# Taking ten filler products out of TensorE's queue near the end of a decoder layer

## What was changed

The function `fill` and its calls are taken out. Each filler product multiplies a 128x128 matrix of ones with 256 columns of an old weight tile into a PSUM bank that is no longer used.

```diff
-            def fill(n):
-
-                for _ in range(n):
-                    mm(end_bank[1][:, 0:256], ones[:, :], wg2[:, 0, 0:256], start=True, stop=True)
-
             for n in range(SLOTS):
...
                 add_experts(n)
-                if WHOLE - 6 <= n < WHOLE:
-                    fill(1 if n < WHOLE - 1 else 5)
```

## What the kernel has to compute

```python
def block(args):
    xb, eb, gb = args
    a = jnp.einsum('nd,nkd->nk', xb, u_tab[eb])
    return jnp.einsum('nk,nkd->nd', gb * jax.nn.gelu(a, approximate=False), v_tab[eb])
...
    x = x + g2[:, None] * _peer(h2, w_peer_q[l], peer_sub_keys[l], peer_u[l], peer_v[l])
return _rmsnorm(x, final_g)
```

## Baseline

| what | us |
|---|---|
| median of the runs | 369.11 |
| profiled execution, time | 369.08 |
| its span on the slowest core | 367.1 |
| spans of the eight cores | 363.1 to 367.1 |
| PE busy | 267.2 (73%) |
| DVE busy | 233.9 (64%) |
| ACT busy | 150.6 (41%) |
| DMA share of the chain that ended last | 43% |

### Its profile

One profiled execution on the slowest core, in us unless ns is written; L12 is line 12 of the kernel. 1 busy time (PEld: TensorE's weight loads), 2 busy tenths in 40 slices (PEclk: granted clock), 3 DMA queues, 4 the chain that ended last, 5 costly groups with the idle time before them and its releaser, 6 DMA issues.

```text
span 367.1 us, 4713 instructions; the slowest of 8 cores (363.1 to 367.1 us)
## 1 busy us (share of the span) xinstructions
PE 267.2 (73%) x1623; PEld 142.0 (39%) x1623; DVE 233.9 (64%) x556; ACT 150.6 (41%) x384; POOL 104.1 (28%) x110
## 2 busy tenths in 40 slices
PE   6799899999999999796165748096483546634682
PEld 2565556577778757683011101011141101101240
DVE  2689699479998584985964436943438754433543
ACT  1732223597965802145262314332333432222234
POOL 2000000075770000275325332044421183352000
PEclk9999989999999999899767596789768595555558
DMA  7999999999999999999999999999999999999991
GB/s 170 301 333 339 330 342 331 343 331 318 329 339 319 343 321 342 331 320 326 336 321 333 342 329 335 332 342 321 338 326 343 331 335 327 342 329 323 332 310 55
DMA packets 18459, 117.37 MB, mean 320 GB/s; under 512 B 2178, under 2 KB 2434, under 8 KB 6658
## 3 DMA queue, kind: packets, MB, share of 16 engines
q0 software_dynamic: 9648, 67.11, 54.3%
q1 hardware_dynamic: 8642, 49.88, 41.3%
q10 hardware_dynamic: 146, 0.07, 0.1%
HBM read 116.80 MB, written 0.26 MB: 319 GB/s over the span
## 4 chain that ended last, share of the span: by engine, by line
DMA 43%; PE 33%; DVE 11%; ACT 6%; issue 4%; POOL 2%; POOLq 0%; SPq 0%; DVEq 0%
DMA ring<-in_experts,expert 19%; DMA ring_more<-in_experts,expert 9%; DMA ring<-in_experts,half_row 8%; DMA ada_early<-in_ada 5%; PE bank L1301 4%; PE bank L1704 4%; PE bank L1302 3%; PE bank L1303 3%; DMA x<-in_x 2%; PE bank L1500 2%; PE bank L1370 2%; PE bank L1347 2%; PE bank L1377 1%; POOL ring L565 1%; POOL ring L555 1%
## 5 line engine op out<-in xcount | busy, mean ns | idle before, releaser
L1704 PE MATMUL bank<-ring,diag 128*64 128x512 f32 x128 | 41.5, 746 | 42.5 <-ACT diag L836 42.3
L555 POOL DMA_INDIRECT ring<-in_experts,expert x41 | 44.7, 1091 | 73.5 <-PE bank L1704 45.6
L1266 DVE CUSTOM_DVE_ANT_0 dot_junk<-ring,h_tok 128x1024 f32<-128x1024 f32 x32 | 38.8, 1227 | 36.7 <-DMA ring<-in_experts,expert 35.7
L831 ACT ACTIVATE gelu<-dots 128x1 f32<-128x1 f32 x64 | 12.9, 201 | 88.7 <-DVE dots L1266 88.4
L1704 PE MATMUL bank<-ring_more,diag 128*64 128x512 f32 x64 | 23.9, 830 | 20.8 <-ACT diag L836 20.8
L1704 PEld LDWEIGHTS bank<-ring,diag 128*64 128x64 f32 x128 | 8.8, 160 | 65.4 <-issue 65.4
L1266 DVE CUSTOM_DVE_ANT_0 dot_junk<-ring_more,h_tok 128x1024 f32<-128x1024 f32 x16 | 19.5, 1228 | 21.6 <-DMA ring_more<-in_experts,expert 21.4
L501 POOL TENSOR_TENSOR wv_lo<-wv_raw,wv_hi 128x512 fp32r<-128x512 f32 x8 | 11.3, 1411 | 71.0 <-DVE score L964 69.9
L555 POOL DMA_INDIRECT ring_more<-in_experts,expert x20 | 20.8, 1040 | 35.5 <-PE bank L1704 34.1
L1266 DVE CUSTOM_DVE_ANT_0 dot_junk<-ring,h_group 128x1024 f32<-128x1024 f32 x12 | 14.7, 1225 | 19.9 <-DMA ring<-in_experts,expert 14.8
L1709 PE MATMUL bank<-ring,diag 128*32 128x256 f32 x96 | 11.6, 570 | 15.8 <-ACT diag L836 13.8
(11 more groups left out here) (334 smaller groups left out, 571.1 us busy)
## 6 DMA issues: line engine op xcount, KB each, us to landing
ada_raw<-in_ada SPq DMA_DIRECT2D x8, 1024.0 KB, 19.4
wa_raw<-in_w_a SPq DMA_DIRECT2D x8, 872.0 KB, 15.5
ada_early<-in_ada SPq DMA_DIRECT2D x6, 1024.0 KB, 20.4
wqo_raw<-in_w_qo SPq DMA_DIRECT2D x8, 512.0 KB, 9.0
wout<-in_wout SPq DMA_DIRECT2D x4, 1024.0 KB, 15.0
wq<-in_wq SPq DMA_DIRECT2D x4, 1024.0 KB, 18.8
wg<-in_g SPq DMA_DIRECT2D x4, 1024.0 KB
x<-in_x SPq DMA_DIRECT2D x4, 512.0 KB, 8.7
```

Of the source, the lines that this page charges most:

```text
L555: pool.indirect_dma_start(out=ring_slot(n), out_offset=None, in_=experts, in_offset=bass.IndirectOffsetOnAxis(ap=expert[:, pair, k:k + 1], ...
L831: own.do(A(gelu[:, n:n + 1], dots[:, n:n + 1], ACT.Gelu))
L1266: V.tensor_tensor_reduce(out=dot_junk[:, n % 2, :], in0=ring_slot(n)[:, 0:D], in1=tokens, scale=1.0, scalar=0.0, op0=ALU.mult, op1=ALU.add ...
L1704: ins = mm(y_bank[below(half), :], diag[:, n % 2, :], v[:, half * D // 2:(half + 1) * D // 2], start=(n == 0), stop=(n == JOINT - 1))
```

## A guess before measuring

The last half rows' transfers were taken to set the pace, followed by a serial tail. At the low clock 0.44 + 0.32 = 0.76 us was added to 369.11, giving 369.87, rounded to 369.85 us, between 369.3 and 370.5.

## Measured

New time over old: 1.0033, so close to no change.

Without the fillers the kernel takes 370.43 us (median) against 369.53 us for the kernel before on the same chip. The medians differ by 0.90 us. The ratio is 1.0033, which is 1.2 us, with a 95% interval of 1.0019 to 1.0047, which is 0.7 to 1.7 us more.

What follows compares the result with a forecast made beforehand.

Steps and rivals of the forecast that it cites:

- the clock of the tail: TensorE behind the last landing: without fillers it stays at the 1.2 GHz level to the end, instead of 2.4 GHz.
- The transfers set the pace and their end doesn't move: End of the kernel: the waits rest on the last half rows' transfers until 361.33 us, and that landing stays put.
- The last row costs 0.44 us more: Last row's products on TensorE, after the last landing: 1.08 us instead of 0.64 at the low clock.
- The squares cost 0.32 us more: Product summing the squares over partitions: weight loads 0.76 us against 0.30; estimated 0.25 to 0.46 more, say 0.32.
- The fillers hold up nothing: Ahead of the last landing: the group of five ends at 358.22 us, the row behind it starts 0.72 us later.
- The sum of 0.76 us is the whole change: Tail of the slowest core: 0.44 for the last row plus 0.32 for the squares, all added to the time.
- The chances: Whole kernel without fillers: faster 0.07, within 0.2% (0.74 us) 0.43, slower 0.50.

## Review

### Why the prediction had the clock of the tail right and the sum wrong

**Main cause.** The fillers held TensorE's clock up for the last microseconds. Without them the granted clock stays at the 1.2 GHz level to the end (on one of eight cores it rose for the squares), and the two TensorE steps behind the last landing take 1.12 instead of 0.67 us (last row) and 0.60 instead of 0.40 us (product on the squares). The stretch from the start of the last row to the end of the span, called the tail here, grew from 5.58 to 6.22 us in the median of the cores. With the same ten fillers put fifteen slots earlier, every last row was again at 1.08 us and the tail at 6.2 us. With the group of five alone the last row was back at 0.64 us on seven of eight cores and the ratio at 1.0001.

How much of the tail's 0.64 us reaches the time is less sure. The span averaged over cores and executions grew by 0.28 ± 0.09 us with the ten put earlier, 0.44 ± 0.12 with only the five singles, 0.39 ± 0.10 with no filler and 0.07 ± 0.09 with the group of five alone. The time of the slowest core did not show it: the ratios were 1.0002, 1.0005, 1.0013 and 1.0001, each with an interval that holds 1. With work added behind the last landing (0.90 us on the chain of most cores), the averaged span grew by 0.92 ± 0.17 us, so this stretch is paid, as far as that error allows.

The Trainium skill says in "TensorE: Matmul & The Clock Gate", section "What's actually happening", that the low clock is the default and that activity releases it. The traces agree: 0.50 in the tail without fillers on seven of eight cores, and 0.93 to 1.00 behind 3.4 to 4.6 us of filler.

**The transfers set the pace and their end doesn't move.** Right as far as can be seen: in both profiles the chain goes from the last landing straight to the last row on the slowest core. The last landing varies by more than a microsecond between executions, so a shift of some tenths can't be ruled out from it. The tail has two VectorE steps ahead of the square and not three, as the third runs beside it; that changes nothing in the sum.

**The last row costs 0.44 us more.** Right: 0.45.

**The squares cost 0.32 us more.** Mis-sized: 0.20. The matrix loads grew from 0.30 to 0.50 us, not to 0.76. The 0.76 us had been read from the same product right behind a filler, where its loads overlapped other work; standing alone, at the low clock, they take 0.50 (changed kernel, core 1):

```profile
362.79 0.50 PEld L1749 LDWEIGHTS bank<-y_ms,quarter_sum 128*128 128x128 f32 x2 [2.41 <-ACT y_junk L794]
```

**The fillers hold up nothing.** True on the slowest core, which is where it had been read, and false on others. In the profile before, on cores 1 and 3, the five fillers ended after row 61 could have started, and rows 61 to 63 ran without any wait for a landing; the chain of core 3 goes through them (L1755 are the fillers, L1709 the rows):

```profile
353.13 1.08 PE bank L1709 x8
354.21 4.57 PE bank L1755 x10
358.77 0.81 PE bank L1709 x8
...
360.09 0.67 PE bank L1709 x8
```

So on some cores taking the fillers out also gives time back. That fits the averages: the three kernels with a slow tail (no fillers, singles only, ten early) have an averaged span 0.37 ± 0.07 us above the kernel before, not 0.6. That the give-back makes up all of this difference was not isolated.

**The sum of 0.76 us is the whole change.** This is the step that failed. The tail's two terms measure 0.65, yet the ratio of 1.0033 is 1.2 us. The squares were put 0.12 too high, which hid a part of what was missing. The forecast of 369.85 us also started from 369.11, and the kernel before later had 369.53 over 40 executions. The forecast had nothing for the time behind the last instruction. In the changed kernel a code load (queue q8) came behind the end of the span on seven of eight cores. The time from the slowest core's end to the end of the execution was 2.30 us in the median of 39 executions, up to 2.96, against 1.98 in the one profiled execution of before. On another chip this time was 2.46 us (median) without fillers against 2.11 in the kernel before, while five variants with some more TensorE instructions, on that chip and one more, stayed at 2.06 to 2.17. That is 0.3 us, and with the tail it makes 0.9 to 1.0, inside the interval of 0.7 to 1.7. With the 0.37 us of the averaged spans in place of the tail's 0.64 it is only 0.7.

That the late load causes the 0.3 us is inferred; it was not tried by itself. Two things speak for it. In the profiles of the changed kernel the time behind the span was 2.74 us where the slowest core's load came after its end, and 2.02 us in the one where it came at 356 us of 362.7. And in 19 of the 39 executions that time was at most 2.21 us, as before, and in the other 20 it was 2.30 to 2.96. What is left up to 1.2 us stays open. The difference of the medians, 0.90 us, leaves nothing to explain; on another chip the same kernel gave a ratio of 1.0013 (0.9998 to 1.0029), which is at most 1.1 us.

The Trainium skill says in "Runtime: NRT & Kernel Launch", section "Instruction fetch mechanics", that instructions are fetched in blocks of 16 KiB by a transfer that is mostly hidden. The rows agree on the size (0.02 MB, one packet). In the kernel whose last row was run three times, without fillers, it does not look hidden: on the seven cores where the load fell into the output, the output took 3.2 to 3.6 us, instead of 2.1 to 2.3 with fillers.

**The chances.** 0.43 for no change and 0.50 for slower came from a sum that lay at the 0.2% line. For a tail of 0.6 us alone that was fair. That the measured change came out clearly above the line owes something to a cost outside the chain that was not in the forecast.

### What to carry to other kernels

A filler on an engine that is off the critical path can be paid back at the end, where a short serial tail runs on that engine after the last transfer. Price it by the tail's own steps at both clock levels, read where each stands alone. Where a change is under 0.3%, compare the stretch behind the last landing on all cores rather than the spans, and look at two things outside the chain: fillers that reach into the next row on the cores that are not the slowest, and where the code loads fall.

### What the runs showed of the hardware that was not expected

- With a code load of 0.02 MB amid the output's transfers the output was 1.0 to 1.4 us longer (3.2 to 3.6 us against 2.1 to 2.3), with the same output instructions. Where the load falls differs between kernels, and also between executions of one: without fillers it came behind the end of the span on seven of eight cores in one profile and on three of eight in another, with the other five 6 to 8 us ahead of the end.
- The raised clock doesn't last to the end by itself. With only the group of five, over at 352.4 us on one core, the last row at 356.0 us took 0.64 us and the squares at 358.2 us took 0.59 us, the time at the low level. On another core of that run the last row started 3.0 us after the fillers and took 1.08 us.
- Bulk traffic stops about 2 us before the last row lands: on core 5 of the kernel before the transfers moved 283 GB/s from 357 to 358 us and 16 to 45 from 359 to 362 us, while the last two rows were released 1.26 us apart. The time between the last landings was mostly 1.2 to 1.3 us at either clock level.
